# A transformer kernel: position encoding by rows moved within SBUF and signed sines, inverses of softmax sums on eight columns

## The diff under test

Rotation: the four permutation matrices and all `rot` products go. In their place are three buffers `moved` of 128x512. For each block Pool waits until ScalarE has put the raw block into SBUF (and until the block three before, which used the same buffer, was rotated), then issues transfers within SBUF that swap its two halves of rows: four of 8 rows for a block of the first block (the rest of a buffer is cleared once), four of 32 rows for a window block, two of 16 rows for a latent query or the shared key. The signs are now in the sine tables. VectorE waits for the moved rows, multiplies them by the signed sines in place, the raw block by the cosines, and adds. The order of the products in `PROJ1` and `PROJ2` is otherwise kept, save that two neighbourhood blocks and a window block move by a few places.

On VectorE the rotations now stand in a row: in the first block all eight ahead of the copies of the values, in a layer the key's and the six queries' ahead of the first `uk` copy, the four window blocks' ahead of the first `va` copy. On Pool the query moves stand ahead of the six key copies, the window moves behind them.

Inverses: VectorE takes the reciprocal of the eight sums in place, and spreads the result over 512 columns by a copy.

Weights: behind the first expert stage SP reads the number of extra rounds of that stage, waits for the last product that uses each slot by itself, loads `w_in` into slots 1, 2, 3 and 0 in this order, waits until the result rows have been read (`y_in`), and then loads `w_out`.

Tables, plans and buffers:

```diff
-    put(second, SECOND_AT, "sin", s)
+    put(second, SECOND_AT, "sin", np.where(p % HD < HD // 2, -s, s))
...
-    put(second, SECOND_AT, "sin_mla", s)
+    put(second, SECOND_AT, "sin_mla", np.where(p % MLA_ROPE < MLA_ROPE // 2, -s, s))
...
-PROJ1 += [("v", 0), ("rot", 7)] + [("v", t) for t in range(1, T)]
+PROJ1 = [("qk", c) for c in range(8)] + [("v", t) for t in range(T)]
 PROJ1 += [("u", c) for c in range(4)] + [("gate", t) for t in range(T)]
 PROJ1_ACT = ("qk", "u", "gate")
...
-PROJ2 = [("cq", 0), ("cq", 1), ("ckv", 0), ("kr", 0), ("ssq", 0), ("na", 0), ("ssq", 1), ("krrot", 0), ("na", 1)]
-PROJ2 += [("uq", h) for h in range(MLA_H)] + [("na", 2)] + [("uqrot", h) for h in range(MLA_H)]
-PROJ2 += [("na", 3)] + [("uk", c) for c in range(MLA_H // 2)] + [("swa", 0)] + [("uv", t) for t in range(T)]
-PROJ2 += [("swa", 1), ("swarot", 0), ("swa", 2), ("swarot", 1), ("swa", 3), ("swarot", 2), ("va", 0), ("swarot", 3)]
-PROJ2 += [("va", t) for t in range(1, T)]
+PROJ2 = [("cq", 0), ("cq", 1), ("ckv", 0), ("kr", 0), ("ssq", 0), ("na", 0), ("ssq", 1), ("na", 1)]
+PROJ2 += [("uq", h) for h in range(MLA_H)] + [("na", 2), ("na", 3)] + [("uk", c) for c in range(MLA_H // 2)]
+PROJ2 += [("uv", t) for t in range(T)] + [("swa", c) for c in range(4)] + [("va", t) for t in range(T)]
 PROJ2_ACT = ("cq", "ckv", "kr", "na", "ssq", "uq", "uv", "swa")
...
+ROPES2 = [("kr", 0)] + [("uq", h) for h in range(MLA_H)] + [("swa", c) for c in range(4)]
+
+
+def rows_moved(w):
+    return [(HD * h + n * s, HD * h + n * (1 - s), n) for h in range(2) for s in range(2)
+            for n in [8 if w == "qk" else HD // 2]] if w in ("qk", "swa") else [
+        (HD, HD + MLA_ROPE // 2, MLA_ROPE // 2), (HD + MLA_ROPE // 2, HD, MLA_ROPE // 2)]
+
+
+BUFFER = {"qk": (0, 1, 2, 0, 1, 2, 0, 1), "kr": (0, 1, 2, 0, 1, 0, 1, 2, 0, 1, 2)}
+
+
+def moved_by(plan, r):
+
+    of = BUFFER[plan[0][0]]
+    return sum(16 * len(rows_moved(w)) for q, (w, _) in enumerate(plan[:r + 1]) if of[q] == of[r])
...
+        moved = [probs[:, 1024:1536], probs[:, 1536:2048], probs[:, 0:512]]
```

SyncE:

```diff
-            for s, w, (c0, n) in [(i, w_in2, c) for i, c in enumerate(IN2)] + [(4, w_out2, (0, 512)),
-                                                                               (5, w_out2, (512, 512))]:
+            def free1(s):
+
                 if SET1_OF[s] == "gu":
-                    sp.wait_ge(ex1["gu"].sem, ex1["gu"].at(n_rounds * (RUNS1 * 2)))
+                    sp.wait_ge(ex1["gu"].sem, ex1["gu"].at(extra * (RUNS1 * 2) + (RUNS1 * 2 - (s in (1, 2)))))
                 else:
-                    sp.wait_ge(ex1["dn"].sem, ex1["dn"].at(n_rounds * (RUNS1 * 4)))
-                load2(s, w, 0, c0, n)
+                    sp.wait_ge(ex1["dn"].sem, ex1["dn"].at(extra * (RUNS1 * 4) + (RUNS1 * 4 - 2 * (s == 3))))
+
+            extra = sp.value_load(rounds_i[0:1, 1:2], min_val=0, max_val=S // C - 1)
+            for s in (1, 2, 3, 0):
+                free1(s)
+                c0, n = IN2[s]
+                load2(s, w_in2, 0, c0, n)
+            for t in range(T):
+                sp.wait_ge(y_in[t].sem, 16)
+            for s in (4, 5):
+                free1(s)
+                load2(s, w_out2, 0, 512 * (s - 4))
```

Pool:

```diff
+            for b in range(3):
+                pool.memset(moved[b], 0.0).then_inc(moved_clear.sem, 1)
+            pool.wait_ge(moved_clear.sem, 3)
+            for c in range(8):
+                pool.wait_ge(took1_a.sem, nth(PROJ1, PROJ1_ACT, PROJ1.index(("qk", c))))
+                if c >= 3:
+                    pool.wait_ge(qk1_ready.sem, c - 2)
+                for to, src, n in rows_moved("qk"):
+                    pool.dma_start(moved[c % 3][to:to + n, :], qk1[src:src + n, c, :]).then_inc(moved_in[c % 3], 16)
...
+
+                def move(r):
+
+                    w, i = ROPES2[r]
+                    x = {"kr": kr_raw, "uq": qk2[:, 8 + i, :], "swa": qk2[:, 4 + i, :]}[w]
+                    pool.wait_ge(took2_a.sem, took2_a.at(nth(PROJ2, PROJ2_ACT, PROJ2.index((w, i))), l))
+                    pool.nop(nofuse=True)
+                    if r >= 2:
+                        pool.wait_ge(rope2.sem, rope2.at(max([1] + [q + 1 for q in range(r) if of2[q] == of2[r]]), l))
+                        pool.nop(nofuse=True)
+                    for to, src, n in rows_moved(w):
+                        pool.dma_start(moved[of2[r]][to:to + n, :], x[src:src + n, :]).then_inc(moved_in[of2[r]], 16)
+
+                for r in range(1 + MLA_H):
+                    move(r)
                 pool.wait_ge(kpe_ready.sem, kpe_ready.at(1, l))
                 pool.nop(nofuse=True)
                 for i in range(MLA_H):
                     pool.tensor_copy(qk2[HD:MLA_D, 14 + i, :], kr_new[HD:MLA_D, :]).then_inc(keys_set.sem, 1)
+                for r in range(1 + MLA_H, len(ROPES2)):
+                    move(r)
```

TensorE (the product of `rot` and its like go; the plan does the rest):

```diff
-                elif w == "rot":
-                    pe.wait_ge(first_in.sem, 16)
-                    pe.wait_ge(took1_a.sem, nth(PROJ1, PROJ1_ACT, PROJ1.index(("qk", i))))
-                    mm = product(b, [(tab(FIRST_AT, "rot"), qk1[:, i, :])])
...
-                    elif w == "uqrot":
-                        pe.wait_ge(took2_a.sem, took2_a.at(nth(PROJ2, PROJ2_ACT, PROJ2.index(("uq", i))), l))
-                        pe.nop(nofuse=True)
-                        mm = product(b[HD:MLA_D, :], [(tab(SECOND_AT, "rot_mla")[0:MLA_D, :], qk2[0:MLA_D, 8 + i, :])])
```

VectorE:

```diff
-                        v.reciprocal(rb.rearrange("p (t j x) -> p t j x", t=T, j=2),
-                                     spread(sums.rearrange("p (j t) -> p t j", j=2), 3, HD))\
+                        v.reciprocal(sums, sums).then_inc(chain.sem, 1)
+                        v.wait_ge(chain.sem, chain.next())
+                        v.tensor_copy(rb.rearrange("p (t j x) -> p t j x", t=T, j=2),
+                                      spread(sums.rearrange("p (j t) -> p t j", j=2), 3, HD))\
                          .then_inc(sg["inverse"].sem, 1)
...
+            for c in range(8):
+                x, m = qk1[:, c, :], moved[c % 3]
+                v.wait_ge(moved1[c % 3].sem, moved1[c % 3].at(moved_by(qk_plan, c)))
+                v.tensor_tensor(m, m, sin1, ALU.mult).then_inc(c1.sem, 1)
+                v.tensor_tensor(x, x, cos1, ALU.mult).then_inc(c1.sem, 1)
+                c1.next()
+                v.wait_ge(c1.sem, c1.next())
+                v.tensor_tensor(x, x, m, ALU.add).then_inc(qk1_ready.sem, 1)
+                v.wait_ge(qk1_ready.sem, c + 1)
...
                 v.wait_ge(proj1.sem, n + 1)
...
-                    v.tensor_copy(v1[:, i, :], b).then_inc(took1_v.sem, 1)
-                else:
-                    v.tensor_tensor(rot_tmp, b, sin1, ALU.mult).then_inc(took1_v.sem, 1)
-                    v.tensor_tensor(qk1[:, i, :], qk1[:, i, :], cos1, ALU.mult).then_inc(c1.sem, 1)
-                    v.wait_ge(c1.sem, c1.next())
-                    v.wait_ge(took1_v.sem, nth(PROJ1, PROJ1_ACT, n))
-                    v.tensor_tensor(qk1[:, i, :], qk1[:, i, :], rot_tmp, ALU.add).then_inc(qk1_ready.sem, 1)
-                    v.wait_ge(qk1_ready.sem, i + 1)
...
-                def rotate(n, x, dst, cos, sin, done, count, part=slice(0, P)):
-
-                    v.tensor_tensor(rot_tmp[part, :], bank[n % 8][part, :], tab(SECOND_AT, sin)[part, :], ALU.mult)\
-                     .then_inc(took2_v.sem, 1)
-                    v.tensor_tensor(dst, x, tab(SECOND_AT, cos)[part, :], ALU.mult).then_inc(c.sem, 1)
+                def rope(r):
+
+                    w, i = ROPES2[r]
+                    part = slice(0, P) if w == "swa" else slice(HD, MLA_D)
+                    x = {"kr": kr_raw, "uq": qk2[:, 8 + i, :], "swa": qk2[:, 4 + i, :]}[w][part, :]
+                    dst = kr_new[part, :] if w == "kr" else x
+                    cos, sin = (tab(SECOND_AT, n + ("" if w == "swa" else "_mla"))[part, :] for n in ("cos", "sin"))
+                    m = moved[of2[r]][part, :]
+                    v.wait_ge(moved2[of2[r]].sem, moved2[of2[r]].at(moved_by(ROPES2, r), l))
+                    v.tensor_tensor(m, m, sin, ALU.mult)
+                    v.tensor_tensor(dst, x, cos, ALU.mult).then_inc(c.sem, 1)
                     v.wait_ge(c.sem, c.next())
-                    v.wait_ge(took2_v.sem, took2_v.at(nth(PROJ2, PROJ2_ACT, n), l))
-                    v.tensor_tensor(dst, dst, rot_tmp[part, :], ALU.add).then_inc(done.sem, 1)
-                    v.wait_ge(done.sem, done.at(count, l))
...
+                    if (w, i) == ("uk", 0):
+                        for r in range(1 + MLA_H):
+                            rope(r)
+                    if (w, i) == ("va", 0):
+                        for r in range(1 + MLA_H, len(ROPES2)):
+                            rope(r)
...
-                        rotate(n, kr_raw[low, :], kr_new[low, :], "cos_mla", "sin_mla", kpe_ready, 1, low)
-                    elif w in ("uqrot", "swarot"):
-                        roped += 1
```

67 lines of the change are left out of this document (25 added, 42 removed).

## The program it belongs to

```python
def apply_partial_rope(t, cos, sin):            # first block, q and k of 8 heads: 16 of 64 channels
    half = ROT_DIM // 2
    t1, t2 = t[..., :half], t[..., half:ROT_DIM]
    return jnp.concatenate([t1 * cos - t2 * sin, t2 * cos + t1 * sin, t[..., ROT_DIM:]], -1)

def apply_rope(x, cos, sin):                    # second block
    x1, x2 = jnp.split(x, 2, axis=-1)
    c = cos[None, :, None, :]
    s = sin[None, :, None, :]
    return jnp.concatenate([x1 * c - x2 * s, x2 * c + x1 * s], axis=-1)

q_pe = apply_rope(q[..., MLA_NOPE:], cos_r, sin_r)          # latent attention: 32 channels a head
k_pe = apply_rope(k_rope[:, :, None, :], cos_r, sin_r)      # one shared key part of 32 channels
q = apply_rope(q.reshape(B, S, SWA_HEADS, HEAD_DIM), cos, sin)      # window attention: all 64
k = apply_rope(k.reshape(B, S, SWA_KV_HEADS, HEAD_DIM), cos, sin)

o = jnp.einsum('bhqk,bkhd->bqhd', p, v)         # every attention: exp(s) @ v, divided by the row sum
```

## Baseline

| | |
|---|---|
| median of three runs | 2306.4 us |
| profiled execution | 2313.13 us |
| its span (first to last instruction) | 2311.4 us |
| TensorE matmuls (PE) | 2053.1 us busy, 89%, 8824 instructions |
| TensorE weight loads (PEld), beside matmuls | 946.0 us, 41% |
| VectorE (DVE) | 673.4 us, 29%, 1218 instructions |
| ScalarE (ACT) | 409.7 us, 18% |
| Pool | 180.1 us, 8% |
| transfers | 578.19 MB, mean 250 GB/s |
| mean granted clock of TensorE | 0.952 |

### Its profile

The page is one execution under the profiler, slowest core; times in us unless marked ns, Lnnn a source line. Parts: engine busy times, 40 slices in busy tenths (PEclk is TensorE's granted clock), DMA queues, the critical chain, the costliest instruction groups (busy, mean ns, idle before and its releaser), DMA issues.

```text
span 2311.4 us, 23964 instructions
## 1 busy us (share of the span) xinstructions
PE 2053.1 (89%) x8824; PEld 946.0 (41%) x8824; DVE 673.4 (29%) x1218; ACT 409.7 (18%) x846; POOL 180.1 (8%) x193
## 2 busy tenths in 40 slices
PE   7997968878199989699999999799989699999996
PEld 3444434333134544354444443335544344444442
DVE  2115431110523574501111111242773311111112
ACT  0023011111111451101111111211551111111111
POOL 3004001110000033000000000000240000000000
PEclk9998979999599989899999999899999799999998
DMA  9022049997711110269999999511010399999995
GB/s 346 1 78 107 30 189 425 424 423 306 300 54 73 37 33 2 97 284 427 429 428 429 428 429 425 210 73 73 8 26 32 135 427 430 428 429 428 429 428 246
DMA packets 69457, 578.19 MB, mean 250 GB/s; under 512 B 8400, under 2 KB 12560, under 8 KB 36224
## 3 DMA queue, kind: packets, MB, share of 16 engines
q1 hardware_dynamic: 58544, 547.64, 57.0%
q0 software_dynamic: 9744, 25.31, 3.5%
q10 hardware_dynamic: 1088, 4.19, 0.5%
HBM read 572.91 MB, written 12.58 MB: 253 GB/s over the span
## 4 chain that ended last, share of the span: by engine, by line
PE 52%; issue 25%; DMA 15%; DVE 7%; ACT 1%; SPq 0%; DVEq 0%; POOLq 0%; ACTq 0%; POOL 0%
PE bank L760 26%; PE bank L849 11%; DMA ring<-in_w_gate_up 7%; DMA ring<-in_w_up 4%; PE bank L792 3%; PE bank L824 2%; PE bank L842 2%; PE bank L803 2%; PE bank L883 2%; DVE arena L1476 2%; PE bank L779 1%; DMA arena<-rows_x,arena 1%; DMA ring<-in_w_down 1%; PE bank L768 1%; DMA ring<-in_w_in 1%
## 5 line engine op out<-in xcount | busy, mean ns | idle before, releaser
L849 PE MATMUL bank<-ring,arena 128*64 128x512 f32 x3072 | 669.9, 594 | 11.8 <-DMA ring<-in_w_up 6.1
L849 PEld LDWEIGHTS bank<-ring,arena 128*64 128x64 f32 x3072 | 217.0, 137 | 448.2 <-issue 423.0
L760 PE MATMUL bank<-xT_or_o,ring 128*128 128x512 f32 (+1 forms) x528 | 231.5, 593 | 0.0
L842 PE MATMUL bank<-ring,arena 128*64 128x512 f32 x768 | 182.5, 628 | 39.7 <-DMA ring<-in_w_gate_up 28.3
L760 PE MATMUL bank<-ring,xT_or_o 128*128 128x512 f32 (+1 forms) x512 | 208.2, 566 | 0.0
L1565 DVE TENSOR_TENSOR arena<-arena,bank 128x512 f32<-128x512 f32 x32 | 22.0, 687 | 614.4 <-PE bank L849 614.4
L760 PE MATMUL bank<-arena 128*128 128x128 f32 (+4 forms) x1228 | 175.8, 299 | 6.1 <-DVE arena L1532 5.5
L760 PEld LDWEIGHTS bank<-arena 128*128 128x128 f32 (+1 forms) x1228 | 151.4, 197 | 47.4 <-issue 42.5
L760 PEld LDWEIGHTS bank<-xT_or_o,ring 128*128 128x128 f32 (+1 forms) x528 | 97.3, 185 | 130.2 <-issue 127.9
L760 PEld LDWEIGHTS bank<-ring,xT_or_o 128*128 128x128 f32 x512 | 97.0, 190 | 107.7 <-issue 91.4
L842 PEld LDWEIGHTS bank<-ring,arena 128*64 128x64 f32 x768 | 62.0, 144 | 148.7 <-issue 147.6
(11 more groups left out here) (273 smaller groups left out, 1624.6 us busy)
## 6 DMA issues: line engine op xcount, KB each, us to landing
ring<-in_w_down SPq DMA_DIRECT2D x80, 2048.0 KB, 18.5
ring<-in_w_gate SPq DMA_DIRECT2D x64, 2048.0 KB, 19.8
ring<-in_w_up SPq DMA_DIRECT2D x64, 2048.0 KB, 22.9
ring<-in_w_gate_up SPq DMA_DIRECT2D x32, 2048.0 KB, 21.3
ring<-in_w_in SPq DMA_DIRECT2D x8, 2048.0 KB, 21.3
ring<-in_w_out SPq DMA_DIRECT2D x6, 2048.0 KB, 20.7
arena<-rows_y ACTq DMA_DIRECT2D x4, 1024.0 KB, 13.3
tables<-in_second_const POOLq DMA_DIRECT2D x3, 1328.0 KB, 13.4
```

Source lines behind the costliest of these rows:

```text
L760: mm = pe.matmul(o, lhs, rhs, start=(i == 0), stop=(i == len(pairs) - 1))
L842: mm = pe.matmul(o[C * n:C * n + C, :], lhs, rhs, start=(i == 0), stop=(i == len(pairs) - 1))
L849: mm = pe.matmul(o[C * half:C * half + C, :], lhs[k], krows[s0 + part][:, k - 4 * part, half * 512:(half + 1) * 512], start=(k == 0), stop ...
```

## Timing with the edit

The kernel now needs 3.1% less time.

The changed kernel takes **2235.0 us** (median of four runs, 2233.6 to 2239.7), the kernel before 2308.9 beside it. The ratio is 0.9686, 95% interval 0.9661 to 0.9710: 72.5 us less, 67 to 78. The forecast was 2229, with a range from 2214 to 2251. The profiled execution took 2235.4 us, 77.8 less than the one before, against a sum of 77.2. That the two agree so closely is luck: two terms came out 8.8 and 2.7 us short, two came out 1.3 and 1.0 us over, and 9.7 us came from pieces that no term had. The stages show it.

A forecast was written before the change was run, and what follows sets the result against it. Bound: mostly matmuls in projections and attention, transfers in expert stages, which shift with their start. Terms 25.7 + 29.9 + 14.2 + 7.4 = 77.2 us, taken off the 2306.4 us median, gave 2229; range 2214 to 2251.

The forecast's parts named there:

- The sign that the layers' expert stages would still be 473 us long: Both layers' expert stages, bound by transfers, would start earlier but keep their length of 473 us.
- Rotation matmuls, 25.7: Projections: 30 products removed at 0.858 us each gain 25.7 us; the replacing transfers stay hidden, landing taken as 5 us.
- Inverses, 29.9: Attention: 20 inverses, each 2.38 us shorter, take 6.3, 11.85 and 11.75 us off TensorE's waits in three stages.
- the 1.9 that the first pair was to keep: First attention, first pair: ScalarE's table loads delay its next exponential, so 1.87 us of TensorE's wait are not gained.
- what is late next: Attention, after the shorter inverses: TensorE itself is late next, while VectorE's next masking starts 2.4 us earlier too.
- The rival of another wait in the inverse's place: Attention: exponentials or masking are just behind; half of the 29.9 and 14.2 us stay, 2251 us; chance 0.1.
- The price of the new operations: Each inverse: eight-column reciprocal 0.17 us, hop about 0.1, spreading copy 0.69; 0.96 us in all against 3.34.
- Clock, 14.2: Attention: matmuls at half clock after the inverse waits return to full rate, (33.2 - 4.8)/2 = 14.2 us.
- The rival of a clock that stays low: Attention: something besides the wait may decide the clock; 14.2 us are not gained, 2243 us; chance 0.15.
- the thought that the transposes alone would bring the low level: Attention, a quarter transposes: they don't count as busy, so the clock falls where they bunch, with or without the wait.
- The stretch at 1.00 (816 to 827): Attention: taken as equally busy but without an inverse wait, at clock 1.00, as evidence that the waits lower it.
- End of the first expert stage, 7.4: Behind the first expert stage: reordered weight loads shorten the last scatter by 4.4 and the first result rows by 3.0 us.

The follow-up runs named there:

- the late moves: Changed kernel with Pool clearing the buffer four or twelve times ahead of each latent query's move in the two layers: 2238.6 us with four, 2291.1 us with twelve.
- the earlier loads: Changed kernel with Pool issuing the neighbourhood bias table loads right behind the last latent product, ahead of the last squares: 2222.0 us, ratio 0.9622.

## Looking back

### Why the prediction came out right, and where it didn't

**What bounds the kernel.** Right. A matmul taken out of a projection was worth its length. A wait taken out of attention was too, where no other one stood behind it. Each expert stage began earlier by as much. The sign that the layers' expert stages would still be 473 us long was missed, as told below.

**Rotation matmuls, 25.7.** 27.0. The first projections lost 6.87 us, eight times 0.858 to the digit. Each layer's lost 10.07 where eleven times 0.858 is 9.4. The timelines of TensorE show where the 0.6 more lie. The key's product and the six queries', whose matrices have 32 columns, come to 0.3 us more than 0.858 each; and the three blocks of eight matmuls that stand next to them take 6.96 to 6.98 us each, where they take 6.87 in the changed kernel. The transfers are hidden, as the late moves show, with a landing of 1.8 us for the assumed 5.

**Inverses, 29.9.** The step itself is right: TensorE's waits for inverses fell from 32.8 us to 0.4 + 1.3 + 0.8. The first attention's idle fell by 6.9 for 6.3; the 1.9 that the first pair was to keep is not at its inverse, yet 1.4 of the 8.3 us that went from the waits there stayed idle elsewhere. The failed step is "what is late next": it named TensorE, and in the layers it was Pool's bias tables. The rival of another wait in the inverse's place thus came true in part, with another engine than it named. In the first layer's waits of the kernel before Pool already stood for these transfers,

```profile
POOL tables L734 <- DMA arena<-in_rpb: 8.9, 1, 8.9
```

without anyone behind it. The slower inverses ahead of the neighbourhood pairs covered that; when they went the cover went too. Profile against profile, it cost 4.4 and 4.7 us of idle time that was counted as won and 1.7 and 3.3 us of clock; by the medians the earlier loads took 13 us back. With the 9.1 us of idle added the idle term is 30.2 for 29.9. I listed who waits for VectorE but did not ask who else delivers to the masking and when.

The price of the new operations was 0.96 us and measured 0.65 (0.19, a hop, 0.43). By the Trainium skill's rule (VectorE: DVE Perf Modes, Mode 2×_2P) the copy was to take 0.37: measured are 0.43, nearer to the rule than to the 0.69 that I chose, which speaks for the higher rate with a source that is read over and over. The sum hardly notices, as predicted.

**Clock, 14.2.** 15.2 measured, and shown to hang on the slow inverses. The agreement is luck here too. By the windows that it counted, the term had 3.2 + 7.7 + 3.3 us in the three stages; measured are 7.4 + 6.5 + 1.3. With the bias tables early the layers' busy times fall by another 1.7 and 3.3 us (to 102.75 and 102.60), so the term was small by 6. The windows that I left out in the first attention, after its last inverse and in the first pair, did come back (1.00 in the whole stage). The rival of a clock that stays low is out, and so is the thought that the transposes alone would bring the low level: with the waits gone it is 1.00 over the whole of a layer's attention.

The stretch at 1.00 (816 to 827) was misread. It is not without such a wait but begins right behind one, of 1.56 us:

```profile
815.34 0.66 PE L834 MATMUL bank<-base,arena 128*128 128x128 f32 x4 [1.56 <-DVE arena L1476]
```

So it shows that one such wait did not bring the low level, and not what attention does without them. The kernel with early bias tables shows that.

**End of the first expert stage, 7.4.** 4.7: the rows' part near (3.5 for 3.0), the scatter mis-sized, 1.2 for 4.4. The row that I took as its lower end was a gather of the same size; the scatter takes 6.8 with the loads out of its way.

**Not in the sum, 9.7.** A change of the size of a table moves every buffer behind it. That the smaller tables cost nothing was true of their own loads only; they were worth 7.5 us of median through the place of the ring. Some 2 us in the first layer and the 1.1 us at the start have no cause shown. Without the ring's gain the kernel takes 2242.5, still inside the range: the range would have held, the closeness of 2229 not.

**From the sum to the median.** I took 77.2 off the median of three runs, 2306.4; 2235.0 came out, 6 above 2229. Beside the changed kernel the kernel before had a median of 2308.9, 2.5 higher. The gain by medians is 74, and the profile's 77.8 has nearly 4 us more: the kernel before spreads over 10 us from run to run, and both its profiles, 2313.1 and 2309.8, lie in the upper half, while the changed kernel's lies in the middle of its own spread.

### What to carry to other kernels

When a wait is taken away, list every engine that delivers something to the consumer behind it, with the time at which each was ready, those idle and uncounted before among them: the one that was second-latest is the next wait. That a transfer is hidden can be tested cheaply, by delaying the hidden work on purpose until it shows; the delay at which it does gives the slack. When a sum agrees with the result, compare it term by term, and stage by stage within a term. And where a buffer's size changes, note the address of each buffer that large transfers write to: 0.3% of the time hung on it here.

### What was not expected of the hardware

- **Place of a transfer's destination.** 431 GB/s into a ring that starts at byte 130304 or 130560 of a partition, 428 at 130944 or 130976: nine profiles at the one rate and five at the other; 7.5 us of 2242.
- **VectorE beside Pool.** The spreading copy took 2.03 us, not 0.43, when it was issued during Pool's operation on two tables, and ended 0.3 us after that. Operations of VectorE on two tensors went from 0.68 to 1.09 us beside Pool's six key copies (667.44 to 673.13):

```profile
667.37 0.68 DVE L1893 TENSOR_TENSOR arena<-arena,tables 32x512 f32<-32x512 f32 x1
668.08 0.98 DVE L1895 TENSOR_TENSOR arena<-arena,probs 32x512 f32<-32x512 f32 x1
668.98 1.09 DVE L1892 TENSOR_TENSOR probs<-probs,tables 32x512 f32<-32x512 f32 x1
```

  This agrees with the Trainium skill (SBUF — State Buffer, SBUF: two separate sides): one pair of ports is shared by the two engines and is held for a whole instruction. The waiting is inferred here from the times side by side, and from the slow copies going when Pool's work was moved: the experiment moved the loads too, and nothing sets the two apart.
- **The clock after a wait.** The first layer's attention of the kernel before and of the kernel with the inverses undone have nearly the same waits for inverses (12.1 and 12.4 us), yet TensorE's busy time is 110.94 us in the one and 106.87 in the other. Behind the layer's longest two waits (2.64 and 2.37 us) the clock fell in both. Behind those of 1.93 and 2.21 us it fell in the first (0.65 and 0.54 in the 3 to 4 us after) and stayed at 1.00 in the other, as it did in the second layer of the kernel before. In attention the waits bring the low clock, but their length alone doesn't say how much of it comes. What else decides stays open.
